# A tenth buffer for raw weights, value projections by token blocks, and an unsplit fp32 gate projection in an eight-core decoder layer

**Profile.** How to read it: one execution, slowest core, us unless ns; L and a number is a source line. 1 busy time by engine, 2 the same in 40 slices (tenths; PEclk the granted TensorE clock), 3 DMA queues, 4 the chain that set the end, 5 groups by cost and what they waited for, 6 DMA issues and landing times.

```text
span 313.5 us, 4528 instructions; the slowest of 8 cores (306.1 to 313.5 us)
## 1 busy us (share of the span) xinstructions
PE 285.2 (91%) x1735; PEld 219.2 (70%) x1735; DVE 203.1 (65%) x330; ACT 179.5 (57%) x286; POOL 75.8 (24%) x60
## 2 busy tenths in 40 slices
PE   0699999999989999987999999999999999999690
PEld 0478879988879976787889897545555586665360
DVE  0287546666782123788626359999989898595474
ACT  2683816253750144477457539789696977552452
POOL 0053002999991008000000003003305330100000
PEclk9969999999999999997999999999999999999976
DMA  6999582736354067965309699899999999999301
GB/s 172 296 290 250 176 250 44 248 91 180 97 170 136 2 123 187 310 149 164 135 2 298 217 288 347 254 286 317 310 294 284 329 304 246 332 312 317 132 2 33
DMA packets 46979, 65.63 MB, mean 209 GB/s; under 512 B 1873, under 2 KB 26841, under 8 KB 46957
## 3 DMA queue, kind: packets, MB, share of 16 engines
q1 hardware_dynamic: 45679, 63.33, 66.5%
q10 hardware_dynamic: 1278, 2.01, 3.2%
HBM read 65.04 MB, written 0.29 MB: 208 GB/s over the span
## 4 chain that ended last, share of the span: by engine, by line
PE 51%; DVE 21%; ACT 10%; DMA 9%; issue 4%; POOL 2%; SPq 1%; POOLq 1%; ACTq 0%; DVEq 0%
PE bank L787 41%; DVE w_lo L560 7%; DMA raw_ring<-in_w_pg 6%; ACT w_hi L1076 4%; DVE conv_y L1455 4%; DVE w_lo_over_keys L560 4%; DMA raw_ring<-in_w_in 3%; DVE w_lo_over_input L560 3%; ACT w_hi_over_keys L1076 2%; PE bank L683 2%; POOL conv_y L1822 2%; PE bank L723 1%; PE bank L741 1%; PE bank L859 1%; ACT keys L1129 1%
## 5 line engine op out<-in xcount | busy, mean ns | idle before, releaser
L560 DVE TENSOR_TENSOR w_lo<-raw_ring,w_hi 128x2048 fp32r<-128x2048 f32 (+1 forms) x21 | 47.2, 2248 | 37.6 <-ACT w_hi L1076 24.6
L787 PE MATMUL bank<-w_hi,h_parts 128*128 128x256 f32 (+2 forms) x368 | 67.5, 285 | 2.4 <-DVE keys L1437 2.4
L787 PEld LDWEIGHTS bank<-w_hi,h_parts 128*128 128x128 f32 (+1 forms) x368 | 53.4, 178 | 4.8 <-issue 4.3
L787 PE MATMUL bank<-h_parts,w_hi 128*128 128x512 f32 x160 | 53.2, 415 | 0.8 <-DVE h_parts L1603 0.8
L787 PE MATMUL bank<-w_lo,h_parts 128*128 128x256 f32 (+2 forms) x184 | 50.8, 279 | 0.0
L1076 ACT ACTIVATE w_hi<-raw_ring 128x2048 fp32r<-128x2048 f32 (+1 forms) x21 | 39.3, 1870 | 3.0 <-DMA raw_ring<-in_w_down 3.0
L787 PEld LDWEIGHTS bank<-h_parts,w_hi 128*128 128x128 f32 x160 | 29.6, 195 | 7.9 <-issue 1.5
L787 PEld LDWEIGHTS bank<-w_lo,h_parts 128*128 128x128 f32 (+1 forms) x184 | 32.5, 176 | 0.0
L787 PE MATMUL bank<-h_parts,w_lo 128*128 128x512 f32 x80 | 32.2, 402 | 0.0
L1822 POOL TENSOR_TENSOR conv_y<-conv_y 128x128 f32<-128x128 f32 x11 | 17.7, 1610 | 54.1 <-DVE conv_y L1455 54.1
L1455 DVE SCALAR_TENSOR_TENSOR conv_y<-bank,conv_cols,conv_y 128x64 f32<-128x64 f32 x88 | 20.5, 278 | 1.3 <-ACT conv_y L1142 0.5
(11 more groups left out here) (268 smaller groups left out, 596.6 us busy)
## 6 DMA issues: line engine op xcount, KB each, us to landing
raw_ring<-in_w_in SPq DMA_DIRECT2D x10, 1024.0 KB, 6.5
raw_ring<-in_w_up SPq DMA_DIRECT2D x7, 1024.0 KB, 11.2
raw_late<-in_w_up SPq DMA_DIRECT2D x6, 1024.0 KB, 9.2
raw_more<-in_w_up SPq DMA_DIRECT2D x4, 1024.0 KB, 9.9
raw_ring<-in_w_down SPq DMA_DIRECT2D x4, 1024.0 KB, 17.7
raw_ring<-in_w_in SPq DMA_DIRECT2D x6, 512.0 KB, 7.2
raw_ring<-in_w_out SPq DMA_DIRECT2D x3, 1024.0 KB, 7.8
raw_over_bias<-in_w_up SPq DMA_DIRECT2D x3, 1024.0 KB, 7.5
```

The source lines that it names most:

```text
L560: ins = eng.tensor_tensor(lo_of(u)[:, cols], raw_of(u)[:, cols], hi_of(u)[:, cols].bitcast(F32), ALU.subtract)
L787: mm = pe.matmul(dst, *((x, w) if weights_move else (w, x)), start=first and n == 0, stop=last and n == 2)
```

**Old kernel.**

| what | value |
|---|---|
| time, median of 3 runs | 315.36 us (314.73 to 315.66) |
| the profiled execution: its time, its span | 315.26 us, 313.5 us |
| spans of the 8 cores | 306.1 to 313.5 us |
| TensorE matmul busy | 285.2 us (91% of the span) |
| VectorE busy | 203.1 us (65%) |
| ScalarE busy | 179.5 us (57%) |
| DMA | 65.63 MB, mean 209 GB/s |
| chain that ended last, by engine | PE 51%, DVE 21%, ACT 10%, DMA 9%, issue 4% |

**Reference program.**

```python
h = rms_norm(x, norm_mix)
proj = (h @ w_in).astype(f32)                       # queries, keys, values of three token mixers
ya = dilated_attention(qa, ka, va, bias_a)          # dilated windows
yb = hgrn2(qb, fb, ib, gb, lb, hgrn_gnorm)          # gated linear recurrence
yc = moba_attention(qc, kc, vc, bias_c)             # block-sparse attention
x = x + concatenate([ya, yb, yc]) @ w_out
u = causal_dwconv(rms_norm(x, norm_ffn) @ w_up, conv_w, conv_b)
ug, uv = split(u, 2)
x = x + (silu(ug) * uv) @ w_down
gate = sigmoid(rms_norm(x, norm_ple) @ w_pg)
x = x + gate * (p @ w_pe)
return rms_norm(x, norm_final)
# x (1, 512, 1024) f32, p (1, 1, 512, 256) f32, D_FF 2816, one layer
```

**Patch.**

- The second half of w_pg joins `WHOLE`: it is multiplied as plain fp32 from the raw buffer, and is loaded in one piece of 512 and two of 256 columns. Its two splits, `start_ple` and `rest_of_ple` go.
- The last two units of w_in, both of values, are made by `late_values`: token blocks 0 and 1 of both, then blocks 2 and 3 of both (order `LATE_VALUES`), with the tasks beside them placed anew. `h_used` now counts blocks 0 and 1 of the last unit, after which parts of the normalised input are free.
- `wait_banks_read`: before a projection reuses the banks of a key unit, it waits for the reads of those banks, and no longer for all that is made of what was read.
- A tenth raw buffer (`raw_over_rows`) joins from unit `UP + 8`; the two `raw_more` buffers join at `UP + 3` and `UP + 4`, and `raw_over_bias` at `UP + 5` (before: `UP + 5`, `UP + 7` and `UP + 2`).
- The split pair over the keys joins one unit earlier, at `OUT + 1`, and ScalarE and VectorE split the w_out units in another order.
- The product with w_pe stays in PSUM until the last w_down unit; ScalarE's copies of it and VectorE's two additions stand behind the root of the row norm. `pe_out` now lies over a split buffer.

```diff
 
-def _pg(k):
-    for c in range(2):
-        _unit("pg", c, ("w_pg", k, DOWN_ROWS, c * 512, 512))
+LAST = [(0, 512), (512, 256), (768, 256)]
+
+
+def _pg(k, pieces):
+    for c0, cols in pieces:
+        _unit("pg", c0, ("w_pg", k, DOWN_ROWS, c0, cols))
 
 
 _down(0, *range(0, FT, DOWN_ROWS))
 _down(1, *range(0, FT, DOWN_ROWS))
 PG = len(UNITS)
-_pg(0)
-_pg(DOWN_ROWS)
+_pg(0, [(0, 512), (512, 512)])
+_pg(DOWN_ROWS, LAST)
 N_UNITS = len(UNITS)
-LAST = [(0, 512), (512, 256), (768, 256)]
 Y_ADD = DOWN + DOWN_UNITS + 2
 
...
-WHOLE = tuple(range(UP + 4, PE_UNIT - 2, 5)) + (DOWN + 1, DOWN + 4, DOWN + 7, PG, PG + 1)
+WHOLE = tuple(range(UP + 4, PE_UNIT - 2, 5)) + (DOWN + 1, DOWN + 4, DOWN + 7) + tuple(range(PG, N_UNITS))
...
 
-SPARE_FROM, OVER_BIAS_FROM, MORE_FROM = OUT + 2, UP + 2, (UP + 5, UP + 7)
+SPARE_FROM, OVER_BIAS_FROM, MORE_FROM = OUT + 2, UP + 5, (UP + 3, UP + 4)
+OVER_ROWS_FROM = UP + 8
 MORE_SLOT = RAW + RAW_LATE
 SPARE_SLOT = MORE_SLOT + RAW_MORE
 OVER_BIAS_SLOT = SPARE_SLOT + 1
-RAW_SLOTS = ring(RAW, {LATE_FROM: list(range(RAW, RAW + RAW_LATE)), SPARE_FROM: [SPARE_SLOT], OVER_BIAS_FROM: [OVER_BIAS_SLOT],
+OVER_ROWS_SLOT = OVER_BIAS_SLOT + 1
+RAW_SLOTS = ring(RAW, {LATE_FROM: list(range(RAW, RAW + RAW_LATE)), SPARE_FROM: [SPARE_SLOT], OVER_BIAS_FROM: [OVER_BIAS_SLOT], OVER_ROWS_FROM: [OVER_ROWS_SLOT],
                        MORE_FROM[0]: [MORE_SLOT], MORE_FROM[1]: [MORE_SLOT + 1]}, held=WHOLE)
 
 
 
-OVER_KEYS_FROM, OVER_INPUT_FROM = OUT + 2, OUT + 3
+OVER_KEYS_FROM, OVER_INPUT_FROM = OUT + 1, OUT + 3
 SPLIT_SLOTS = ring(SPLIT, {OVER_KEYS_FROM: [SPLIT], OVER_INPUT_FROM: [SPLIT + 1]}, WHOLE)
 
...
     12: {6: [("q_turn", 11)]},
     13: {8: [("q_turn", 12)], 15: [("score", 6)], 18: [("score", 7)], 21: [("turn", 6), ("score", 8)],
-         24: [("turn", 7), ("score", 9)], 28: [("turn", 8), ("score", 10)], 31: [("turn", 9), ("score", 11)]},
-    14: {4: [("turn", 10)], 7: [("weigh", 4), ("weigh", 5)], 9: [("turn", 11)], 12: [("weigh", 6), ("weigh", 7)], 20: [("mix_turn", 0)]},
+         24: [("turn", 7), ("score", 9)], 28: [("turn", 8), ("score", 10)], 31: [("turn", 9), ("score", 11)], 36: [("turn", 10)]},
+    14: {3: [("weigh", 4), ("weigh", 5)], 6: [("turn", 11)], 8: [("weigh", 6), ("weigh", 7)], 11: [("mix_turn", 0)]},
     OUT: {0: [("weigh", 8), ("weigh", 9), ("weigh", 10), ("weigh", 11)], 1: [("mix_turn", 2)]},
 }
 TASKS = {u: [t for _, ts in sorted(at.items()) for t in ts] for u, at in BESIDE.items()}
 
 
+LATE_VALUES = ((13, 0), (13, 1), (14, 0), (14, 1), (13, 2), (13, 3), (14, 2), (14, 3))
 AHEAD_OF_TAKE = {11: TASKS[11].index(("score", 5)) + 1}
-AHEAD_OF_HIGH = {11: AHEAD_OF_TAKE[11], 14: TASKS[14].index(("weigh", 5)) + 1}
+AHEAD_OF_HIGH = {11: AHEAD_OF_TAKE[11]}
 AHEAD_OF_LOW = {11: AHEAD_OF_TAKE[11], 13: TASKS[13].index(("q_turn", 12)) + 1, 14: TASKS[14].index(("weigh", 5)) + 1}
 MIXED = {0: (0, 3), 1: (3, 2), 2: (5, 3)}
...
         raw_ring = sb("raw_ring", [P, RAW, UNIT])
+        final = ExitStack()
+        pe_out = sb("pe_out", [OWN, D], F32, final)
...
 
+        raw_more = sb("raw_more", [P, RAW_MORE, UNIT])
         w_hi_over_input = sb("w_hi_over_input", [P, UNIT], F32R)
         w_lo_over_input = sb("w_lo_over_input", [P, UNIT], F32R)
-        raw_more = sb("raw_more", [P, RAW_MORE, UNIT])
         act_x = sb("act_x", [P, FT, 2 * OWN], F32R)
-        ple_x = sb("ple_x", [P, KT, 2 * OWN], F32R)
+
         conv_y = sb("conv_y", [P, CONV, 2, 2, OWN])
         last = ExitStack()
...
         up_rows = sb("up_rows", [TOK, 2, PAIR])
-        pe_out = sb("pe_out", [OWN, D])
+        raw_over_rows = sb("raw_over_rows", [P, UNIT])
         factor = sb("factor", [TOK, 1])
-        unused = sb("unused", [P, 455])
+        unused = sb("unused", [P, 455 + KT * 2 * OWN - D])
         w_hi_over_keys = sb("w_hi_over_keys", [P, UNIT], F32R)
         w_lo_over_keys = sb("w_lo_over_keys", [P, UNIT], F32R)
...
                     sp.wait_ge(logits, HEADS)
-                elif u == MORE_FROM[0]:
-                    sp.wait_ge(h_used, 3)
-                elif u == MORE_FROM[1]:
-                    sp.wait_ge(unit_done, FRONT)
+                elif u == OVER_ROWS_FROM:
+                    sp.wait_ge(mix_turned, 3)
+                elif u in MORE_FROM:
+                    sp.wait_ge(h_used, 1 + MORE_FROM.index(u))
                 elif before_in(u, raw_slot) is not None:
...
 
+            def wait_banks_read(u):
+
+                if kind_of(u) in ("k", "kq"):
+                    pe.wait_ge(k_scaled, UNITS[u][1] + len(key_pairs(u)))
+                    if kind_of(u) == "kq":
+                        pe.wait_ge(q_rows_ready, KQ_UNITS.index(u) + 1)
+                else:
+                    wait_taken(pe, u)
+
             def projection(u):
 
                 kind, _, _ = UNITS[u]
@@ -795,7 +814,7 @@
                 else:
                     wait_lo(pe, u)
                 if u >= 2:
-                    wait_taken(pe, u - 2)
+                    wait_banks_read(u - 2)
                 hi, lo = hi_of(u).rearrange("p (k c) -> p k c", c=PAIR), lo_of(u).rearrange("p (k c) -> p k c", c=PAIR)
                 first = banks_of(u)
...
                             mm.then_inc(unit_done, 1)
+                        elif k == KT - 1 and t == 1:
+                            mm.then_inc(block_done, 1)
+                        beside(u, place)
+                        place += 1
+
+            def late_values():
+
+                place = 0
+                for u, t in LATE_VALUES:
+                    if t == 0:
+                        wait_lo(pe, u)
+                        wait_banks_read(u - 2)
+                    hi, lo = hi_of(u).rearrange("p (k c) -> p k c", c=PAIR), lo_of(u).rearrange("p (k c) -> p k c", c=PAIR)
+                    dst = banks[banks_of(u) + t // 2][:, t % 2 * PAIR:(t % 2 + 1) * PAIR]
+                    for k in range(KT):
+                        mm = three_passes(dst, hi[:, k, :], lo[:, k, :], h_parts[:, t, 0, k, :], h_parts[:, t, 1, k, :],
+                                          k == 0, k == KT - 1, weights_move=True)
+                        if k == KT - 1 and t == TT - 1:
+                            mm.then_inc(unit_done, 1)
                         elif k == KT - 1 and u == FRONT - 1:
                             mm.then_inc(h_used, 1)
                         elif k == KT - 1 and t == 1:
                             mm.then_inc(block_done, 1)
-                        beside(u, place)
+                        beside(13 if place < 6 * KT else 14, place % (6 * KT))
                         place += 1
 
...
 
-            for u in range(FRONT):
...
+
+            late_values()
 
...
 
-                _, c, ((_, k0, nk, _, _),) = UNITS[u]
-                if u in WHOLE:
-                    pe.wait_ge(raw_full[raw_slot(u)], raw_count(u))
-                    pe.wait_ge(ple_gained, 1 + k0 // DOWN_ROWS)
-                    w = raw_of(u).rearrange("p (k c) -> p k c", c=512)
-                else:
-                    wait_lo(pe, u)
-                    pe.wait_ge(ple_lo, 1)
-                    hi, lo = hi_of(u).rearrange("p (k c) -> p k c", c=512), lo_of(u).rearrange("p (k c) -> p k c", c=512)
+                _, _, ((_, k0, nk, c0, width),) = UNITS[u]
+                pe.wait_ge(raw_full[raw_slot(u)], raw_count(u))
+                pe.wait_ge(ple_gained, 1 + k0 // DOWN_ROWS)
+                w = raw_of(u).rearrange("p (k c) -> p k c", c=width)
                 for i, (at, n) in enumerate(LAST):
-                    if at // 512 != c:
+                    if not c0 <= at < c0 + width:
                         continue
-                    cols, dst = slice(at % 512, at % 512 + n), GATE_BANK[i][0:OWN, 0:n]
+                    cols, dst = slice(at - c0, at - c0 + n), GATE_BANK[i][0:OWN, 0:n]
                     for k in range(k0, k0 + nk):
                         if u == PG and k == 2:
                             turn_y(1)
-                        if u in WHOLE:
-                            mm = pe.matmul(dst, ple_h[:, k, :], w[:, k - k0, cols], start=k == 0, stop=k == KT - 1)
-                        else:
-                            mm = three_passes(dst, hi[:, k - k0, cols], lo[:, k - k0, cols], ple_x[:, k, 0:OWN],
-                                              ple_x[:, k, OWN:2 * OWN], k == 0, k == KT - 1, weights_move=True)
+                        mm = pe.matmul(dst, ple_h[:, k, :], w[:, k - k0, cols], start=k == 0, stop=k == KT - 1)
                     if k0 + nk == KT:
                         mm.then_inc(gate_done, 1)
-                    elif at + n == 512 * (c + 1):
+                    elif at + n == c0 + width:
                         mm.then_inc(unit_done, 1)
 
...
                 elif u == OVER_INPUT_FROM:
-                    act.wait_ge(h_used, 2)
+                    act.wait_ge(unit_done, FRONT)
                 act.activation(hi_of(u), raw_of(u), ACT.Copy).then_inc(whi_ready, 1)
 
...
                 beside(u, taking, splitting)
```

(45 more changed lines are left out.)

**Effect.** The edit saved 1.6% of the run time.

The changed kernel takes 310.38 us (median of 4 runs, 309.26 to 310.88), against 315.51 us for the kernel before, timed beside it. The ratio is 0.9841 with a 95% interval of 0.9802 to 0.9879: 1.6% faster. One run of the kernel before, at 335.58 us, had the cores of a die at a lower clock and is left out of the ratio. The profiled execution has a span of 308.8 us where before had 313.5.

A forecast was written before the change was run, and what follows sets the result against it. The prediction took VectorE and TensorE between them to pace the work, mostly left alone by the change. From 315.4 us it took 6.2 (end), 2.0 (front) and 0.3 (loads), giving 306.9 us, range 303.5 to 311.0.

The forecast's parts named there:

- the second half is another 3.6 us, so the last product is ready near 298.2, not 305.7: End, second half of the gate projection: multiplied raw after the first half ends at 294.62, it takes 7.5 us off the path.
- VectorE takes back 1.3 us: End: column pieces finish closer together than VectorE's 0.68 us operations on 512 columns allow, returning 1.3 us of the gain.
- the end was forecast at 6.2 us: End of the kernel: 7.5 us off the path by raw weights, 1.3 us taken back by VectorE, net -6.2 us.
- 1.8 us of idling and about as much of slow clock can go, net 2 us: Front, first late value unit: the wait for low parts of keys and slow products after it go, some returns; net -2 us.
- earlier loads, 0.3 us: Weight loads: two over the input's space go first and a tenth buffer joins, filling idle transfer time; -0.3 us.

The follow-up runs named there:

- The whole front part, alone: Kernel before with `wait_banks_read`, `late_values`, the moved tasks and the new order of w_out splits; loads, buffers and end as before: 315.53 us, ratio 1.0017.

**Why the prediction was right or wrong.**

The forecast was 306.9 us with a range of 303.5 to 311.0; measured were 310.38 us. The direction and the place were right, and the time lies near the upper edge of the range. The size was not right: 5.1 us came where 8.5 were forecast, as one term was mis-sized and another had the wrong mechanism. That the range held the time is in part luck: a loss of 1.3 us that does not exist stood against a gain of the end that was put about 3.5 us too high.

**The main cause of the measured gain.** Before the change, ScalarE and VectorE each had the split of the first late piece of w_pg in their program ahead of the work on the last row half of y. ScalarE idled for those weights (7.84 us on core 4, until 292.10); the gain of y (its multiplication by the norm's gain, `ple_h`), whose input TensorE had turned at 289.3, was made at 296.25. TensorE waited 3.10 us for the operand that is made of it, until 297.72, and the second split, behind the same work, began at 298.43. In the timeline of that core:

```profile
294.04 2.29 DVE L560 TENSOR_TENSOR w_lo_over_keys<-raw_ring,w_hi_over_keys 128x2048 fp32r<-128x2048 f32 x1 [5.54 <-ACT w_hi_over_keys L1076]
...
296.25 0.42 DVE L1482 TENSOR_TENSOR ple_h<-bank,gain_cols 128x256 f32<-128x256 f32 x1
...
297.72 1.09 PE L787 MATMUL bank<-w_hi_over_keys,ple_x 128*64 128x512 f32 x2 [3.10 <-DVE ple_x L1490]
...
298.43 1.91 ACT L1076 ACTIVATE w_hi_over_input<-raw_late 128x2048 fp32r<-128x2048 f32 x1
```

The change takes the splits away. With the second half multiplied raw, alone and with the loads of before, the kernel took 310.68 us (ratio 0.9869), and the time from the last turn of y to the end fell from 24.0 us in the mean to 20.2, as in the full change. That the order is the cause is shown by the kernel before with all its splits and passes, in which only that one split was moved behind the work on y: 310.53 us (ratio 0.9874), the same 20.2 us in the mean. The two splits then start 3.22 us apart and not 6.33, which is 3.1 us of the gain. The other 0.8 us of the mean go with the clock: in the profiled execution of before, five cores had a granted clock of 0.50 to 0.72 in their last three-pass products (298 to 302 us), behind TensorE's waits, and took 14.1 to 15.2 us from the first split to the last gate, where the other three took 13.6. With the order changed all eight take 10.5 or 10.6, at a clock of 1.00.

The Trainium skill says this of the queues (PSUM — Partial Sum Buffer, section "Engine vs sequencer instructions"): "ScalarE/VectorE/GpSimdE queues are strict FIFO." By that rule, the trace agrees: the gain of 0.42 us waited 7 us behind a split of other data.

**The step "the second half is another 3.6 us, so the last product is ready near 298.2, not 305.7": mis-sized.** The row that I priced from, 3.62 us for sixteen records of 256 columns, is 512 columns over four blocks of rows, 1 MB: eight products, with two records each. The second half is 2 MB, so it takes twice that by the same row, and measured 7.05 us (3.60 and two of 1.89, overlapping). The last piece was read at 301.06 on core 0, 12.7 us after the turns of y, where core 4 of before took 16.85. The term was 7.5 us and should have been near 4.

**The step "VectorE takes back 1.3 us": no such loss.** With the raw products at their real length the column pieces finish about 1.7 us apart (gates at 297.67, 299.34 and 301.06), and VectorE is done with the second piece at 301.30. It then idles 0.33 us for the last gate, which ends at 301.53. From the last gate to the start of the last row scaling it was 3.70 us both before (305.70 to 309.40) and after (301.06 to 304.76). Net, the end was forecast at 6.2 us and gave 3.8 in the mean of the cores, 4.2 against the slowest core of before (24.4 to 20.2).

**TensorE pays for the raw products.** This the forecast did not weigh. For 512 columns over four blocks the raw products take 3.62 us and the three passes 2.96 at full clock. The Trainium skill has it as "True FP32: 4 passes through PE array" (FP8 and Floating Point Precision, section "TensorE Precision Notes"), by which the raw form would cost, as an estimate, 4/3 of three passes. The rows give 3.62/2.96 = 1.22, and the measurement decides. What the raw form buys is that the end hangs on nothing but TensorE: 20.2 us on every core, where the splits in the new order have 19.5 to 21.8.

**The step on the front, "1.8 us of idling and about as much of slow clock can go, net 2 us": failed.** The wait of 1.83 us for the keys before the late value units went, and one of 1.62 us for the low parts of the queries came 2.6 us later. The stretch is held by ScalarE and VectorE, whose list of keys, splits and query parts did not get shorter. The looser wait alone, put into the kernel before, shortened the front (first turn of the mix to last turn of the residual rows) by 0.35 us on the cores at full clock (51.6 to 51.25), and the kernel took 314.23 us, a ratio of 0.9975 (0.9941 to 1.0009), which includes no change. The whole front part, alone, took 315.53 us, ratio 1.0017 (0.9975 to 1.0059), with 52.1 or 52.2 us on every core: 0.5 us more than before, with a wait of 1.4 us before the last turn of the mix, where before had one of 0.74 before the turn ahead of it. That the earlier places of the tasks make it is argued, not shown.

The slow clock was read as a price of the wait on every core. It was on three of eight before (front of 53.2 and not 51.6 us), with a granted clock of 0.79 averaged over 8 us (part of them at 1.2 and part at 2.4 GHz) after waits of 1.82 and 1.83 us; core 1 waited 1.80 us and kept 1.00. With the raw arithmetic alone one core had it after a wait of 1.73 us. After, one core of eight still has it, with 0.88 over 10 us, and with the whole front part alone none had it. So a wait of this length brought it on some cores only, and which core it hit differed from run to run. What it adds to the time of the slowest core these runs do not tell apart from the scatter.

**The step "earlier loads, 0.3 us": not contradicted.** The load that had waited 13.4 us for the logits did go earlier (it waited 1.2 us after the change), and the full change with the loads of before took 310.91 us (ratio 0.9884, 0.9851 to 0.9917), which is not told apart from the full change (0.9802 to 0.9879). With those loads TensorE waited in the down projection for split weights on three cores, 0.7 to 1.7 us, and with the new ones on none. So the loads do take waits away on some cores, and what that is worth to the slowest core is not shown.

What stays open: whether the raw gate saves anything that the order alone does not, since 0.9869 and 0.9874 have wide intervals; and what the sum kept in PSUM and the narrower last pieces add, as they were not run alone. The 20.2 us from the last turn of y to the end were there without either.

**What to carry to other kernels.**

Look at the end of each engine's program for an operation that waits for a late load while work that is ready stands behind it; moving that one operation gave as much as the rewritten arithmetic here (310.53 against 310.68 us, ratios 0.9874 and 0.9869). When a wait is loosened, ask which engine's list held it: if that list stays as long, the wait comes back at the next use. And price a group of matmuls by the bytes of weights it covers, not by its count of records, since one plain fp32 product left two here.

**What the runs showed of the hardware.**

A plain fp32 product left two records (eight for the four products of 512 columns), and on TensorE it cost only 1.22 times the three passes over the same weights (3.62 against 2.96 us for 1 MB), before the cost of the split (1.91 us on ScalarE and 2.29 on VectorE). Of waits of 1.7 to 1.8 us at the same instruction, some were followed by a lower granted clock (0.79 over 8 us, after 1.83 us on core 4 of the kernel before and after 1.73 us on a core with only the raw arithmetic changed) and some were not (1.00 after 1.80 us on core 1 of the kernel before). In both kernels named here the stretch cost its core 1.6 us. The longest one, on a core of the kernel with one split moved, followed a wait of 2.56 us, had 0.57 over 8 us and cost 3.7. At the kernel's end, three passes over 1 MB of weights took 4.46 us on core 4 of the kernel before (granted clock 0.63 over 298 to 302 us), where six other cores took 2.95 to 2.97.
